# Expert rows of the last three slots combined by one-hot products on TensorE

## The edit

`p` below is the number of slot pairs: the last slot has the number 2p. The results of the last three slots are no longer taken from DRAM: 2p - 2 and 2p - 1 stay in `yy`, 2p goes to `ylast`. VectorE makes three one-hot tables (row of a slot to token of a tile), and TensorE adds each slot's rows to each token tile by a product with the one-hot table. In the row tables, an index that points at one of these slots is replaced by that of a row of zeros, `ZERO_ROW`. The first gather of every token tile is issued when the stores up to slot 2p - 3 have landed, ahead of GpSimd's last weight subtraction; the second gather of a tile adds onto the first in SBUF. Each token tile is now the sum of four operands on TensorE: one gathered sum through the identity and three one-hot products.

```diff
-FILL = (NS - NE) // 2
+FILL_AT = NE + 1 - 3
+FILL = (NS - FILL_AT) // 2
+LAST_BANK = (2, 0, 6, 4, 2)
+LATE = 3
+ZERO_ROW = NS * CAP
...
+        first_late, beyond = r1[:, 18, 9:10], pair_of(7)
+        then(dve.tensor_scalar(first_late, pairs, 2.0 * CAP, float((NE + 1 - LATE) * CAP), MUL, ADD))
+        then(dve.tensor_scalar(beyond, pair_of(6), first_late, None, ALU.is_ge))
+        then(dve.scalar_tensor_tensor(out=beyond, in0=beyond, scalar=float(ZERO_ROW), in1=pair_of(6), op0=MUL, op1=MAX))
+        dve.tensor_copy(row_i[:, :, :].rearrange("p t i -> p i t"), beyond)
...
         low(1, 2 * pairs - 3)
         low(0, 2 * pairs - 2)
+        pool.wait_ge(y_st[0], 16 * (pairs - 1 + FILL))
+        pool.wait_ge(y_st[1], 16 * (pairs - 1 + FILL))
+        carry(2, row_i[:, 0, 0:1])
+
+        def rows_of(t, i):
+
+            pool.indirect_dma_start(out=ysum[:, t, :], out_offset=None, in_=y_d,
+                                    in_offset=bass.IndirectOffsetOnAxis(ap=row_i[:, t, i:i + 1], axis=0),
+                                    bounds_check=ZERO_ROW, compute_op=ADD if i else ALU.bypass).then_inc(yg_in[t], 16)
+
+        for t in range(NT):
+            rows_of(t, 0)
         low(1, 2 * pairs - 1)
-        pool.wait_ge(y_st[0], 16 * (pairs + 1 + FILL))
-        pool.wait_ge(y_st[1], 16 * (pairs + FILL))
-        carry(2, row_i[:, 0, 0:1])
         for t in range(NT):
-            for i, buf in enumerate((ya, yb)):
-                pool.indirect_dma_start(out=buf[:, t, :], out_offset=None, in_=y_d,
-                                        in_offset=bass.IndirectOffsetOnAxis(ap=row_i[:, t, i:i + 1], axis=0),
-                                        bounds_check=NS * CAP - 1).then_inc(yg_in[t], 16)
+            pool.wait_ge(yg_in[t], 16)
+            rows_of(t, 1)
...
+        def add_rows(t, rows, start=False, stop=False):
+
+            lhs, src = (ident[:, :], ysum[:, t, :]) if rows is None else (
+                onehot[rows][:, t, :], ylast[:, :] if rows == LATE - 1 else yy[:, rows, :])
+            for q in range(2):
+                mm = pe.matmul(psum[:, LAST_BANK[t] + q, :], lhs, src[:, q * 512:(q + 1) * 512], start=start, stop=stop)
+            return mm
+
+        def add_gathered(t):
+
+            pe.wait_ge(yg_in[t], 32)
+            add_rows(t, None)
+
+        pe.wait_ge(hots, 3)
+        add_rows(0, 0, start=True)
         turn_act(2 * pairs)
+        pe.wait_ge(y_act, 2 * pairs)
+        pe.wait_ge(y_dve, 2 * pairs)
+        add_rows(0, 1)
+        add_rows(1, 0, start=True)
         down(0, 2 * pairs)
-        keep_clock(1, 44)
+        add_gathered(0)
+        add_rows(1, 1)
+        pe.wait_ge(y_act, 2 * pairs + 1)
+        pe.wait_ge(y_dve, 2 * pairs + 1)
         for t in range(NT):
-            pe.wait_ge(yg_in[t], 32)
-            if t >= 4:
-                pe.wait_ge(f_gated, t - 3)
-            for q in range(2):
-                for buf in (ya, yb):
-                    mm = pe.matmul(psum[:, 2 * (t % 4) + q, :], ident[:, :], buf[:, t, q * 512:(q + 1) * 512],
-                                   start=(buf is ya), stop=(buf is yb))
-            mm.then_inc(f_both, 1)
+            if t == 4:
+                pe.wait_ge(f_gated, 1)
+            if t >= 2:
+                add_rows(t, 0, start=True)
+                add_rows(t, 1)
+            if t:
+                add_gathered(t)
+            add_rows(t, LATE - 1, stop=True).then_inc(f_both, 1)
...
-        store_y(1, 2 * pairs - 1)
-        y_left(0, pairs, 2 * pairs)
-        store_y(0, 2 * pairs)
+        act.wait_ge(e_used, 2 * pairs + 1)
+        act.activation(ylast[:, 0:512], psum[:, 5, :], ACT.Copy).then_inc(y_act, 1)
...
+        def one_hots(last):
+
+            for j in range(LATE):
+                ins = dve.tensor_copy(tokf[:, j:j + 1], slot_i[:, bass.ds(last - (LATE - 1) + j, 1)])
+            then(ins)
+            for j in range(LATE):
+                ins = dve.tensor_scalar(tokrel[:, j, :], iota[:, 0:NT], -float(P), tokf[:, j:j + 1], MUL, ADD)
+            then(ins)
+            for j in range(LATE):
+                ins = dve.tensor_tensor(onehot[j][:, :, :], iota[:, :].unsqueeze(1).to_broadcast([P, NT, P]),
+                                        tokrel[:, j, :].unsqueeze(2).to_broadcast([P, NT, P]), ALU.is_equal)
+            ins.then_inc(hots, 1)
...
             if early > 0:
                 a_low(b - 1)
+            if last:
+                one_hots(b)
...
-        y_right(0, pairs, 2 * pairs)
+        dve.wait_ge(e_used, 2 * pairs + 1)
+        dve.tensor_copy(ylast[:, 512:D], psum[:, 6, :]).then_inc(y_dve, 1)
```

More of the change, by code:

```diff
@@ L172, in build @@
     mod2_d = nc.dram_tensor("mod2_d", [2, 4 * D], F32, kind="Internal").ap()
-    y_d = nc.dram_tensor("y_d", [NS * CAP, D], F32, kind="Internal").ap()
+    y_d = nc.dram_tensor("y_d", [NS * CAP + 1, D], F32, kind="Internal").ap()
     ident = keep("ident", [P, P])
@@ L325, in build @@
     gfb = place("gfb", R0 + 13 * K, [P, D])
-    ya = place("ya", 20 * K, [P, NT, D])
-    yb = place("yb", 40 * K, [P, NT, D])
-    yo = place("yo", 60 * K, [P, NT, D])
+    ysum = place("ysum", 44 * K, [P, NT, D])
+    onehot = [place("onehot0", 64 * K, [P, NT, P]), place("onehot1", 125 * K + 256, [P, NT, P]),
+              place("onehot2", CV0 + 4 * K + 256, [P, NT, P])]
+    tokf = place("tokf", R0 + 3 * K + 256, [P, LATE])
+    tokrel = place("tokrel", R0 + 3 * K + 288, [P, LATE, NT])
+    ylast = place("ylast", 88 * K, [P, D])
+    yo = place("yo", 138 * K, [P, NT, D])
     fsq = place("fsq", 84 * K, [P, D])
@@ L604, in late_tables @@
         then(dve.scalar_tensor_tensor(out=pair_of(6), in0=pair_of(2), scalar=float(CAP), in1=pair_of(4), op0=MUL, op1=ADD))
-        dve.tensor_copy(row_i[:, :, :].rearrange("p t i -> p i t"), pair_of(6))
         over_e = r1[:, 17, 0:NS - NE]
@@ L646, in experts_pool @@
     def experts_pool(pool):
-        pool.wait_ge(h2_st, 16 * NT)
+        pool.wait_ge(h2_st, 16 * (NT + 1))
         pool.wait_ge(slots, 1)
@@ L710, in gate_inputs @@
         def gate_inputs():
-            sp.wait_ge(consts, 6)
+            sp.wait_ge(consts, 14)
+            sp.dma_start(y_d[ZERO_ROW:ZERO_ROW + 1, :].rearrange("o (a b) -> o a b", b=P // 2),
+                         mask[0:1, 0, :].bitcast(F32).unsqueeze(1).to_broadcast([1, 2 * D // P, P // 2])).then_inc(h2_st, 16)
             for d in range(2):
@@ L735, in _ @@
             n = g - 2 * NRAW_ADA
-            if 0 <= n < NS - NE:
-                sp.dma_start(y_d[(NE + n) * CAP:(NE + n + 1) * CAP, :],
+            if 0 <= n < NS - FILL_AT:
+                sp.dma_start(y_d[(FILL_AT + n) * CAP:(FILL_AT + n + 1) * CAP, :],
                              a["x_sample"][0, (n % (NT - 1)) * P:(n % (NT - 1) + 1) * P, :]).then_inc(y_st[n % 2], 16)
@@ L789, in _ @@
         down_weights(0, 0, own(0))
-        sp.wait_ge(h2_st, 16 * NT)
+        sp.wait_ge(h2_st, 16 * (NT + 1))
         down_weights(2, 0, own(2))
@@ L1668, in slot @@
                     x_high(1 - s, b + 1, q, early == 0)
-            if early >= 2:
+            if early >= 2 and not last:
                 store_y(s, b - 2)
@@ L2134, in _ @@
                 dve.wait_ge(f_both, t + 1)
-                dve.tensor_tensor(yo[:, t, :], flat[:, (t % 4) * D:(t % 4 + 1) * D], bg2[:, min(t, 1), :], MUL).then_inc(f_gated, 1)
+                dve.tensor_tensor(yo[:, t, :], flat[:, LAST_BANK[t] * 512:LAST_BANK[t] * 512 + D], bg2[:, min(t, 1), :], MUL).then_inc(f_gated, 1)
             if t:
```

## What the kernel has to compute

```python
weights = gp_sel * topv
idx = gsel * EXPERTS_PER_GROUP + topi
combine = jnp.einsum('nk,nke->ne', weights, jax.nn.one_hot(idx, N_EXPERTS, dtype=jnp.float32))
g = jnp.einsum('nd,edf->nef', x, p['w_e_gate'])
u = jnp.einsum('nd,edf->nef', x, p['w_e_up'])
act = jax.nn.silu(g) * u * combine[:, :, None]
out = jnp.einsum('nef,efd->nd', act, p['w_e_down'])
...
x = x + gate2 * hier_moe(h2, p)
y_sample = rms_norm(xs, norm_final_g)
```

## Where the time went without the edit

| | us |
|---|---|
| median of 3 runs | 783.56 (781.51 to 788.5) |
| profiled execution, its own time | 786.58 |
| its span in the trace | 784.7 |
| PE busy | 713.9 (91%) |
| DVE busy | 525.4 (67%) |
| ACT busy | 343.3 (44%) |
| POOL busy | 197.4 (25%) |

### Its profile

The page is one execution under the profiler, slowest core; times in us unless marked ns, Lnnn a source line. Parts: engine busy times, 40 slices in busy tenths (PEclk is TensorE's granted clock), DMA queues, the critical chain, the costliest instruction groups (busy, mean ns, idle before and its releaser), DMA issues.

```text
span 784.7 us, 11389 instructions
## 1 busy us (share of the span) xinstructions
PE 713.9 (91%) x4535; PEld 617.7 (79%) x4535; DVE 525.4 (67%) x767; ACT 343.3 (44%) x462; POOL 197.4 (25%) x83
## 2 busy tenths in 40 slices
PE   2899999999989898999999999999279999999995
PEld 1589999999788788898889898887258888877742
DVE  2457999999576655643445637447589889888518
ACT  4651222524133333344276121124358888786403
POOL 4005222223100000000000000000029999796350
PEclk9999999999999999999999999999699999999998
DMA  9944144565306434533333432433948999899464
GB/s 312 349 143 144 55 162 162 171 232 190 111 11 120 64 67 114 112 108 108 108 116 108 168 108 76 166 134 149 390 145 341 387 416 402 367 386 376 152 236 191
DMA packets 80452, 150.23 MB, mean 191 GB/s; under 512 B 11668, under 2 KB 63216, under 8 KB 73712
## 3 DMA queue, kind: packets, MB, share of 16 engines
q1 hardware_dynamic: 62192, 121.25, 45.4%
q10 hardware_dynamic: 14320, 17.77, 6.3%
q0 software_dynamic: 3888, 10.49, 3.9%
HBM read 138.31 MB, written 20.09 MB: 202 GB/s over the span
## 4 chain that ended last, share of the span: by engine, by line
PE 50%; DVE 25%; DMA 9%; ACT 5%; issue 4%; POOL 3%; ACTq 2%; POOLq 0%; DVEq 0%
PE psum L906 14%; DVE psum L1794 14%; PE psum L1198 7%; PE psum L1156 5%; PE psum L475 3%; PE psum L469 3%; PE psum L470 3%; PE psum L853 3%; DMA down_raw<-in_w_e_down 2%; PE psum L1003 2%; DMA xg<-h_d,slot_b 1%; DMA w_raw<-in_w_in 1%; PE psum L1050 1%; POOL down_l L680 1%; PE psum L922 1%
## 5 line engine op out<-in xcount | busy, mean ns | idle before, releaser
L906 PE MATMUL psum<-hh,w_h 128*128 128x320 f32 x608 | 144.6, 319 | 2.2 <-ACT modrow L1490 1.9
L906 PE MATMUL psum<-hl,w_h 128*128 128x320 f32 x608 | 138.9, 310 | 0.0
L906 PE MATMUL psum<-hh,w_l 128*128 128x320 f32 x608 | 138.8, 309 | 0.0
L657 POOL DMA_INDIRECT xg<-h_d,slot_i x14 | 33.2, 2370 | 379.0 <-DVE slot_i L575 371.6
L1794 DVE SCALAR_TENSOR_TENSOR psum<-conv,taps,psum 128x760 f32<-128x760 f32 x106 | 107.6, 1015 | 3.6
L906 PEld LDWEIGHTS psum<-hh,w_h 128*128 128x128 f32 x608 | 99.9, 189 | 8.8 <-issue 5.7
L906 PEld LDWEIGHTS psum<-hl,w_h 128*128 128x128 f32 x608 | 102.1, 189 | 0.0
L906 PEld LDWEIGHTS psum<-hh,w_l 128*128 128x128 f32 x608 | 101.9, 188 | 0.0
L680 POOL TENSOR_TENSOR down_l<-down_raw,down_h 128x2048 fp32r<-128x2048 f32 x16 | 88.3, 5519 | 21.2 <-ACT down_h L1600 20.8
L2057 DVE TENSOR_TENSOR w_l<-w_raw,w_h 128x2048 fp32r<-128x2048 f32 x26 | 77.3, 2975 | 11.4 <-ACT w_h L1606 11.4
L845 POOL TENSOR_TENSOR w_l<-w_raw,w_h 128x2048 fp32r<-128x2048 f32 x9 | 41.7, 4636 | 147.8 <-ACT w_h L1321 147.8
(11 more groups left out here) (351 smaller groups left out, 1384.1 us busy)
## 6 DMA issues: line engine op xcount, KB each, us to landing
w_raw<-in_w_ada SPq DMA_DIRECT2D x20, 1024.0 KB, 8.8
w_raw<-in_w_in SPq DMA_DIRECT2D x20, 1024.0 KB, 5.5
down_raw<-in_w_e_down SPq DMA_DIRECT2D x17, 1024.0 KB, 12.0
w_raw<-in_w_e_gate SPq DMA_DIRECT2D x13, 1024.0 KB, 6.7
w_raw<-in_w_e_up SPq DMA_DIRECT2D x13, 1024.0 KB, 9.9
y_d<-yy ACTq DMA_DIRECT2D x17, 512.0 KB, 8.2
y_d<-in_x_sample SPq DMA_DIRECT2D x10, 512.0 KB, 7.4
w_more<-in_w_ada SPq DMA_DIRECT2D x4, 1024.0 KB, 11.8
```

Source lines behind the costliest of these rows:

```text
L657: pool.indirect_dma_start(out=xg[:, s, :], out_offset=None, in_=h2_d, in_offset=bass.IndirectOffsetOnAxis(ap=index, axis=0), bounds_check= ...
L906: mm = pe.matmul(psum[:, p + q, 0:HALF], w, r[:, k, q * HALF:(q + 1) * HALF], start=(k == 0 and x == 0), stop=(k == KT - 1 and x == 2))
```

## On the chip

The edit cost 1.6% of the run time.

| | us | ratio to before, 95% interval |
|---|---|---|
| before, median (10 runs beside the change) | 784.47 | |
| after, median (10 runs, 794.47 to 800.53) | 796.38 | 1.0155 [1.0125, 1.0184] |
| profiled execution after, own time / span | 799.22 / 797.4 | |

The change made the kernel 1.55% slower. The busy sums hardly say why: TensorE's busy time grew from 713.9 to 725.6 us, that of GpSimd from 197.4 to 203.2. The stage has to be read.

A forecast was written before the change was run, and what follows sets the result against it. The prediction took TensorE, with four operands a token, to set the end: the last sum 3.2 us later than before, plus 1.5 us for the late weight subtraction, giving 788.3 us, range 782 to 796.

The forecast's parts named there:

- what the change removes, and what sets the end: End of the span: last store and gathers leave the path; TensorE at 6.9 us a token replaces VectorE's 3.7 as pace.
- the figure of the sum: After the last down product, ending at 750.0: seventeen operands left on TensorE at 1.72 us each, 29.2 us.
- the term for four operands a tile less the shorter end: Last sum on TensorE: ready at 779.2 where it was used at 775.96 before, so 3.2 us later.
- I add 1.5 us: GpSimd's last weight subtraction: behind five gathers it ends near 740, when TensorE wants it; 1.5 us allowed for longer issues.
- the length of the issues: Five early gathers on GpSimd: 1.31 us apiece, out at 734.5; an issue beside VectorE's subtractions had taken 2.53 us.
- The opposing case: All five issues take 2.8 us, TensorE waits 7 us, accumulating gathers land late: 795 us; slower by over 1% had 0.30.

## Afterwards

### Why the prediction was wrong

The prediction was 788.3 us with a range of 782 to 796; the kernel took 796.38 us, 1.55% more than before. "Slower by over 1%", which came true, had a chance of 0.30; "within 1%" had 0.62.

- **Main cause of the outcome.** From the start of the last slot's gate and up products to the end (the stage), the changed kernel takes 63.5 us and the kernel before 51.7, which is 11.8 us longer. 8.7 us of it is the weight subtraction of the slot before the last, which GpSimd could only start behind five early gathers, and these only when a store had landed: TensorE stood still for 5.7 us and then ran at a granted clock of 0.50, which cost 3.0 us more. The other 3.2 us is the balance of four operands a tile against the shorter end. With the subtraction given to VectorE and the gathers still early, TensorE no longer stopped for it, and the stage fell from 63.5 to 56.6 us. With unused products that kept TensorE busy through the stop, it fell by 3.1 us. With the subtraction on VectorE and the gathered sums taken last, 55.0 us were left, 3.3 over the kernel before.
- **Right: what the change removes, and what sets the end.** The prediction said that the store and the gathers behind the last slot leave the path and that TensorE, with 6.9 us a tile, takes over from VectorE's 3.7. The trace shows 29.20 us of operands behind the last down product, the figure of the sum, and VectorE waiting for each of the last tiles. With ten of the twenty operands left out, the stage fell by 14.6 us and VectorE set the pace again.
- **Right: the term for four operands a tile less the shorter end, 3.2 us.** It was measured as 3.3 in the kernel with the subtraction on VectorE and the gathered sums taken last.
- **The step that failed: "I add 1.5 us" for the late subtraction.** It measured 8.7. The prediction let the gathers start when GpSimd falls idle, at 727.9 in the trace of before, and end at 734.5, so that the subtraction ends near 740, 7 us after the stage begins. In the trace of after it ended at 747.05, 13.2 us after the stage begins. Some 5 of these 6 us are the later start of the issues: GpSimd fell idle 2 us later in the stage, and then came 2.9 us in which it waited for the store of an earlier slot and went on to its first issue. Some 2 us are longer issues (8.6 us for the five instead of 6.5, with one of 2.75 us and one of 1.62 beside VectorE's work), and the subtraction itself ran 0.9 us shorter. The wait for the store was in the diff, and the prediction gave it no time, although the trace of before had that store landing 3.0 us after 727.9. It feared the length of the issues instead; but with ten operands left out, all five issues took 1.41 us or less, and TensorE still stood for 5.4 us.
- **Missing: the clock.** No term of the sum held the price of TensorE standing still. Half a clock behind a stop of 5.7 us cost 3.0 us.
- **The opposing case was near by luck.** The prediction's way to a clearly slower end was five long issues, a wait of 7 us and late accumulating gathers, with 795 us. The number is near, but the way was another: two of the five issues were long, the store came late, the half clock was added, and the accumulating gathers had landed when TensorE asked for them.
- **Still open.** With the subtraction on VectorE alone the executions spread from 787.0 to 797.9 us. Of two traces, at 790.31 and 793.75, the difference lies ahead of the stage; the slowest were not seen in a trace. The medians of the kernels with the subtraction on VectorE lie some 3 to 4.5 us higher than the stage accounts for, and why isn't shown; so the 8.7 us are shown for the stage, and the medians give back less (with the gathered sums taken last, 7.0 us above the kernel before remain, instead of 11.9). The plain remedy, the five gathers behind the subtraction on GpSimd, was not run.

### What to carry to other kernels

An engine's queue runs in order: before work is put "early" into the queue of an engine that also feeds the bottleneck, look up when its own wait ends (here a store that the trace of before already showed landing late) and how long it issues, and compare that with the moment at which the item behind it is wanted. A wait on TensorE has to be priced twice, once for the stop and once for the clock behind it: here a stop of 5.70 us cost 3.0 us more, one of 1.71 us nothing more. And moving work from a transfer at the end onto TensorE only pays as far as the engine that set the pace before has time to spare: here VectorE's 3.7 us a tile left room for two operands, not for four.

### What the runs showed of the hardware

- An indirect gather's issue took GpSimd 1.00 us alone, and 2.75 us while VectorE ran a subtraction of 128x2048 in f32 with two inputs in SBUF (733.47 to 735.75 in the trace after). The Trainium skill, in "GPSIMD Engine Reference", section "Key points", says that GpSimd shares its SBUF interfaces with VectorE and contends with VectorE instructions that have two SBUF inputs; the trace agrees, and gives the size for an issue.
- What counted was which of the two began first. In all eight traces, an issue of a plain gather that began while VectorE ran a weight subtraction with two inputs in SBUF ended 0.86 to 0.94 us after that subtraction (736.66 against 735.75 in the trace after, 712.80 against 711.90 in that of before), and one of an accumulating gather 1.41 to 1.44 us after it. An issue that began before the subtraction, or with it, was not lengthened, though the two then ran side by side: 1.01 us from 738.03 on, with the subtraction from 738.05 on, in the kernel with the gathered sums taken last.
- The accumulating gathers' issues took mostly 1.54 to 1.58 us in the changed kernel, against 1.00 for a plain one. All ten gathers of the changed kernel, plain and accumulating, landed after 6.4 us in the median, against 6.0 and 6.2 for the two plain kinds of before.
- Behind a stop of TensorE of 5.70 us the granted clock was 0.50 over 5.9 us, behind one of 3.86 us in another kernel 0.68 over 5.3 us, and behind one of 1.71 us in a third it stayed at 1.00.
